# A hybrid decoder trunk on eight cores: mask added by VectorE, keys stacked in halves, new order on every engine

### What is the reference?

```python
z = rms_norm(x, norm_g) @ w_in            # split: aq ak av ag | bq bkv bbg bg | cu cg | mg
# A: 4 heads, two maps each: w = softmax(q0 k0 + mask) - lam * softmax(q1 k1 + mask); oa = w @ v
# B: 8 heads in 2 groups: compressed keys (31 blocks), selected blocks, window; gated sum
sc = einsum(q, k) * scale;  p = softmax(where(key_pos <= qpos, sc, -1e30));  o = p @ v
# C: trailing means over 2, 4, 8, 16 positions, less the token, times c_w
merged = sum_b sigmoid(mg[b]) * ((o_b * silu(gate_b)) @ w_branch[b])
x = x + merged @ w_out
```

### What was edited?

- The mask is no longer a product. DVE adds it: `mx` now reads the map from PSUM, adds `mask` and writes `Pr`; the maximum and the exponential read `Pr`. The wait for a free `Pr` buffer moves from ACT to that addition, and the next B map's product waits for the addition (`masked`), not the exponential.
- B's keys are stored once per group with the high half in one block of 64 rows and the low half in the other, and the query's high and low operands hold the same 64 rows twice, with two heads of one group side by side in their 128 columns. Two products (`both`) then give all four cross terms. Writing them takes four pieces of 64 rows on ACT and on DVE where there were two, and for the keys four where there were two. `csc` likewise.
- `SCHEDULE` and `STREAM` are new from end to end.

```diff
-STREAM = """sw.0 sw.1 bq.0 bq.1 ag.0 ag.1 aq.0 cmp.0 aq.1 bg.0 bg.1 ak.0 cg.0 cg.1 ak.1 mg0.0 mg0.1 mg0.2 ph.0 mg0.3 ph.1 ph.2 ph.3 mg1.0
+STREAM = """sw.0 sw.1 bq.0 bq.1 ag.0 ag.1 cmp.0 aq.0 bg.0 bg.1 aq.1 mg0.0 mg0.1 ak.0 cg.0 cg.1 mg0.2 ak.1 mg0.3 ph.0 ph.1 ph.2 ph.3 mg1.0
...
-        KB_hi, KB_lo = sb("KB_hi", [P, 2, SEQ], F32R, early), sb("KB_lo", [P, 2, SEQ], F32R, early)
+        KB = sb("KB", [P, 2, G, SEQ], F32R, early)
...
+        def keys_of(n, g, t):
+            return KB[rows_of(n), :, g, 2 * t * P:2 * (t + 1) * P].rearrange("p b (t s) -> p t b s", t=2)
+        def queries_of(q, n, g):
+            return q[rows_of(n), AH + 2 * g:AH + 2 * g + 2, :]
...
+                        for g in range(G):
+                            ins = act.activation(keys_of(g, g, t), tr_bank[rows_of(g), :].rearrange("p (t b s) -> p t b s", t=2, b=2), ACT.Copy)
...
-                    if n >= 2:
-                        wait_pt_made(act, pt_jobs[n - 2])
-                    act.activation(Pr[:, n % 2, :], map_bank(a), ACT.Exp, bias=negmax[:, n % 2:n % 2 + 1],
+                    act.activation(Pr[:, n % 2, :], Pr[:, n % 2, :], ACT.Exp, bias=negmax[:, n % 2:n % 2 + 1],
...
-                    dve.tensor_reduce(negmax[:, n % 2:n % 2 + 1], map_bank(a), AX.X, ALU.max, negate=True).then_inc(maxed, 1)
+                    if n >= 2:
+                        wait_pt_made(dve, pt_jobs[n - 2])
+                    elif n == 0:
+                        wait_tr_made(dve, ("rrow", 0))
+                    dve.tensor_tensor(Pr[:, n % 2, :], map_bank(a), mask[:, :], ALU.add).then_inc(masked, 1)
+                    dve.wait_ge(masked, n + 1)
+                    dve.tensor_reduce(negmax[:, n % 2:n % 2 + 1], Pr[:, n % 2, :], AX.X, ALU.max, negate=True).then_inc(maxed, 1)
...
+            def both(o, u, k, stop):
+                pe.matmul(o, Q_hi[:, u, :], k, start=True, stop=False)
+                return pe.matmul(o, Q_lo[:, u, :], k, start=False, stop=stop)
...
-                    three(map_bank(a), (Q_hi[:, uq, :], Q_lo[:, uq, :]), k, True, False)
-                    pe.matmul(map_bank(a), identb[:, :], mask[:, :], start=False, stop=True).then_inc(scores, 1)
+                    if u == "A":
+                        ins = three(map_bank(a), (Q_hi[:, uq, :], Q_lo[:, uq, :]), (KA_hi[:, uk, :], KA_lo[:, uk, :]), True, True)
+                    else:
+                        ins = both(map_bank(a), uq, KB[:, uk, (uq - AH) // 2, :], True)
+                    ins.then_inc(scores, 1)
```

More of the change, by code:

```diff
@@ L16 @@
 WINDOWS = (2, 4, 8, 16)
-STREAM = """sw.0 sw.1 bq.0 bq.1 ag.0 ag.1 aq.0 cmp.0 aq.1 bg.0 bg.1 ak.0 cg.0 cg.1 ak.1 mg0.0 mg0.1 mg0.2 ph.0 mg0.3 ph.1 ph.2 ph.3 mg1.0
-    mg1.1 mg1.2 mg1.3 cu.0 cu.1 mg2.0 mg2.1 mg2.2 mg2.3 av.0 av.1 wb2.0 wb2.1 wb1.0 wb0.0 wb1.1 wb0.1 wo.0 wo.1 wo.2 wo.3""".split()
+STREAM = """sw.0 sw.1 bq.0 bq.1 ag.0 ag.1 cmp.0 aq.0 bg.0 bg.1 aq.1 mg0.0 mg0.1 ak.0 cg.0 cg.1 mg0.2 ak.1 mg0.3 ph.0 ph.1 ph.2 ph.3 mg1.0
+    mg1.1 mg1.2 mg1.3 cu.0 cu.1 mg2.0 mg2.1 mg2.2 mg2.3 wb2.0 av.0 av.1 wb2.1 wb1.0 wb0.0 wb1.1 wb0.1 wo.0 wo.1 wo.2 wo.3""".split()
 ITEM = 2048
@@ L26 @@
 SCHEDULE = """
[L27 to L42, removed]
@@ L43 @@
-    own wo.0, mtr 1, own wo.1, own wo.2, final 0, own wo.3, final 1
+    x 0, split sw 0, x 1, split sw 1, x 2, split sw 2, x 3, split sw 3, kv sw 0, kv sw 1, kv sw 2, split sw 4, x 4, kv sw 3, split sw 5,
+    kv sw 4, x 5, split sw 6, x 6, kv sw 5, own bq.0, split sw 7, x 7, ssq 0, bbg, ssum 0, ssum 1, ownh, osum, ssq 1, own bq.1, qs bq,
+    kv sw 6, consts, sums, kv sw 7, kd sw 0, kd sw 1, qn bq, ks sw 0, ks sw 1, qtr bq, split cmp 0, own ag.0, rdiag, drain bbg, split cmp 1,
+    kd sw 2, split cmp 2, own ag.1, kn sw 0, ks sw 2, kd sw 3, drain ag, ks sw 3, cmp 0, kn sw 1, own aq.0, own bg.0, kn sw 2, qtd bq,
@@ new lines @@
+    gate ag, kn sw 3, ktr sw 0, own bg.1, own aq.1, ktr sw 1, cmp 1, split cmp 3, ktd sw 0, qs aq, ktd sw 1, qn aq, cmp 2, gates, drain bg,
+    rrow, sc 4, cmp 3, mx 4, sc 5, split ak 0, qtr aq, split ak 1, ps 4, qtd aq, mx 5, own mg0.0, cmpd 0, own mg0.1, own cg.0, split ak 2,
+    pt 4, cmpd 1, own cg.1, ps 5, sc 6, mx 6, kv ak 0, xb 0, kv ak 1, ps 6, sc 7, pt 5, own mg0.2, gate bg, ptd 4, pt 6, ptd 5, split ak 3,
+    own mg0.3, sc 8, mx 7, ptd 6, drain mg0, mx 8, split ak 4, kv ak 2, drain cg, gtr bg, ps 7, ps 8, xb 1, kv ak 3, sc 9, pt 7, ptd 7, mx 9,
```

90 lines of the change are left out of this document (55 added, 35 removed).

### Where does the old version spend its time?

How to read it: one execution, slowest core, us unless ns; L and a number is a source line. 1 busy time by engine, 2 the same in 40 slices (tenths; PEclk the granted TensorE clock), 3 DMA queues, 4 the chain that set the end, 5 groups by cost and what they waited for, 6 DMA issues and landing times.

```text
span 201.2 us, 3595 instructions; the slowest of 8 cores (199.7 to 201.2 us)
## 1 busy us (share of the span) xinstructions
PE 192.4 (96%) x1154; PEld 129.5 (64%) x1154; DVE 81.3 (40%) x169; ACT 68.7 (34%) x145; POOL 32.5 (16%) x53
## 2 busy tenths in 40 slices
...
DMA packets 8258, 53.51 MB, mean 266 GB/s; under 512 B 944, under 2 KB 1200, under 8 KB 2224
## 3 DMA queue, kind: packets, MB, share of 16 engines
...
HBM read 53.01 MB, written 0.26 MB: 265 GB/s over the span
## 4 chain that ended last, share of the span: by engine, by line
PE 80%; DMA 11%; SPq 2%; issue 2%; ACT 1%; DVE 1%; POOL 0%; DVEq 0%; ACTq 0%; POOLq 0%
PE PS L1087 11%; DMA ring<-wst 11%; PE PS L1031 8%; PE PS L1095 8%; PE PS L1097 8%; PE PS L1096 8%; PE PS L1255 7%; PE PS L1103 4%; PE PS L1063 4%; PE PS L1036 4%; PE PS L1040 3%; PE PS L1225 2%; PE PS L1238 2%; PE PS L1050 2%; PE PS L1070 2%; PE PS L1081 2%
## 5 line engine op out<-in xcount | busy, mean ns | idle before, releaser
L1031 PE MATMUL PS<-ring,ho 128*64 128x256 f32 x160 | 19.0, 384 | 2.3 <-DMA ring<-wst 1.8
L1087 PE MATMUL PS<-ring,ho 128*64 128x512 f32 x88 | 21.0, 601 | 0.0
L1095 PE MATMUL PS<-kv_hi,hT_hi 128*128 128x512 f32 x48 | 20.5, 426 | 0.0
L502 POOL TENSOR_SCALAR st<-st 128x4 f32<-128x4 f32 (+3 forms) x12 | 3.2, 267 | 105.9 <-DVE st L827 63.1
L1096 PE MATMUL PS<-kv_lo,hT_hi 128*128 128x512 f32 x48 | 19.6, 409 | 0.0
L1097 PE MATMUL PS<-kv_hi,hT_lo 128*128 128x512 f32 x48 | 19.6, 409 | 0.0
L690 ACT ACTIVATE Pr<-PS,st 128x512 f32<-128x512 f32 x12 | 8.2, 688 | 29.3 <-DVE st L911 19.9
L1031 PEld LDWEIGHTS PS<-ring,ho 128*64 128x64 f32 x160 | 11.4, 136 | 9.2 <-issue 5.1
L503 POOL TENSOR_TENSOR st<-st,half_pow 128x4 f32<-128x4 f32 (+3 forms) x12 | 14.0, 1168 | 1.8
L1255 PE MATMUL PS<-WT,xn_sb 128*128 128x256 f32 x64 | 14.1, 381 | 0.0
L1255 PEld LDWEIGHTS PS<-WT,xn_sb 128*128 128x128 f32 x64 | 12.1, 190 | 2.4 <-issue 0.8
...
## 6 DMA issues: line engine op xcount, KB each, us to landing
...
```

Source lines behind the costliest of these rows:

```text
L1031: ins = pe.matmul(bank[rows_(m), 0:HB], ho[:, k, HALO:QH], w[:, o:o + HB], start=k == 0, stop=k == NK - 1)
L1087: ins = pe.matmul(bank[rows_(n), :], ho[:, k, HALO:QH], w[:, o:o + BW], start=k == 0, stop=k == NK - 1)
L1095: pe.matmul(o, s[0], m[0], start=start, stop=False)
```

### What were the times without the change?

| what | value |
|---|---|
| median of 3 runs | 202.55 us (202.19 to 203.41) |
| the profiled execution, its own time | 202.77 us |
| its span, slowest core (6) | 201.2 us |
| PE busy | 192.4 us, 96% |
| DVE, ACT, POOL busy | 81.3, 68.7, 32.5 us |
| loaded | 53.51 MB, mean 266 GB/s |
| other cores' spans | 199.7 to 201.0 us |

### Faster or slower?

Faster: a run takes 2.5% less time than it did.

| | before | after |
|---|---|---|
| median of the runs | 202.79 us (202.19 to 203.41, 4 runs) | 197.83 us (196.75 to 198.03, 4 runs) |
| ratio | | 0.975, 95% interval 0.972 to 0.978 |
| span of the slowest core | 201.2 us | 196.5 us |
| PE busy | 192.4 us | 185.7 us |
| DVE busy | 81.3 us | 90.6 us |

The forecast was 197.3 us (196.1 to 199.5). The size is right to 0.5 us. Three terms behind it are not, and the change's two halves, arithmetic and order, depend on each other in a way that the forecast did not see; the experiments show both.

What follows compares the result with a forecast made beforehand. TensorE, busy 96% of the 201.2 us span, was taken as the bound. Terms -5.11 - 1.17 + 0.65 + 0.36 = -5.27 took 202.77 to 197.5, as median 197.3 us; range 196.1 to 199.5.

Steps and rivals of the forecast that it cites:

- Part 1, products: TensorE's maps: eight B products, twelve mask products and four small csc products go, saving 5.11 us (bounds 0 to 5.11).
- Rival (d): Removed products had filled waits or part of their pace is not theirs; half of 5.11 comes, 199.9 us; chance 0.04.
- Part 2, additions: VectorE's mask additions, 12 x 0.8 = 9.7 us more work, are covered by PE's own work: cost 0.
- The cover at the A maps: A stage: map 0's scaling on VectorE done at 6.9, pt 0 may start at 7.9, leaving 1.0 us to spare.
- rival (c): Every map's addition is exposed on in-order VectorE, 9.7 us against the gain of 5.3: 207.0 us, slower; chance 0.04.
- Part 2, the query in pieces: B's key and query halves written in four pieces of 64 rows where there were two: cost 0, at most 0.5 us.
- 3.7 us of products behind the query's: B stage: PE products the new order puts behind the query's transposes, taken to cover VectorE's and ScalarE's pieces.
- Part 3, the front: Start: bbg and osum between bq.0 and bq.1, VectorE's wait ahead of ag.0 gone; saves 1.17 us (0.5 to 1.2).
- Part 4, the end: Tail: wb2.0 and wb1.0 move earlier, so wb0.0 waits for ScalarE's oA; costs 0.65 us (0 to 1.1).
- Part 5, the order: Rest of the order: four more changes between fp32r and fp32 on PE, costing 0.36 us; late loads no risk.
- What would show it: Signs listed: PE busy about 5 us lower at the same share; wrong if map-stage gaps, low clock outside 30-40, late loads.

Runs made afterwards that it cites:

- order only: Kernel before with only the new SCHEDULE and STREAM, masks and third products kept on TensorE; mean span 198.6 us against 199.7 for before (-1.1).
- old order: Changed kernel with the SCHEDULE and STREAM of before; 203.2 us against 199.7 for before on one core (+3.5), +3.0 on ten cores at a lower clock.
- query first: Changed kernel with VectorE's low half of B's query queued ahead of kn sw 2; mean span 194.3 us against the changed kernel's 194.9; median 197.82 us.
- old tail: Changed kernel with the last part as before: wb2.0 behind av.1, otr ahead of wb1.0; mean span 194.9 us, the same as the changed kernel.
- mask on PE: Changed kernel with the mask as a TensorE product again, maximum and exponential from PSUM; mean span 197.4 us against the changed kernel's 194.9.
- the doubled addition: Changed kernel with each map's mask addition done twice on VectorE; mean span 198.4 us, -1.6 against before, +3.3 against the changed kernel.

### Why was the prediction right, and where not?

Before core 6 against after core 4, the slowest of each, both with a clock drop at the front: 201.2 - 196.5 = 4.7 against 5.27 forecast.

- **Part 1, products (5.11): right.** From order only to after the stages give 3.25 and 0.65 where the products less the new waits make 3.21 and 0.71. Rival (d), half of the products' gain, is out. By the 131 ns of the Trainium skill, "TensorE: Matmul & The Clock Gate", section Back-to-back issue gap, the middle's 4.17 would be 16 x 0.131 + 0.44 = 2.5, an estimate that the trace does not bear out.
- **Part 2, additions (0): right in the time, incomplete in the reason.** An addition takes 0.690 us, the row chosen, and PE waits for none of the twelve. The cover at the A maps was forecast at 1.0 us and is 0.46. The forecast took as harmless that the wait for a free `Pr` buffer moves to the addition, because the old exponential had the same wait. In the new order that is so; in the old one the waits at the maps are 4.0 us. There the outcome is rival (c)'s, slower than before, which had a chance of 0.04 for the new order. But it is not by its mechanism: not each of twelve additions is exposed, at 9.7 in all. Four waits at maps, by the buffer and by what is queued behind a blocked addition, 2.5 us at the pieces and a clock drop make it up.
- **Part 2, the query in pieces ("cost 0, at most 0.5"): wrong.** PE waits 0.96, and 0.6 comes back when the query goes first. The step that failed is "3.7 us of products behind the query's": it counted PE's cover and not what stands ahead on VectorE's queue, kn sw 2 with its 0.97 us of wait for GpSimd. And the pieces are new work, since each half is written twice. A piece of 64 rows is no cheaper: KB's four of 64x512 take 0.688 each, as KB_lo's whole of 128 rows. The Trainium skill, "VectorE: DVE Perf Modes", section Why `tensor_reduce` can't reduce along partition axis, has each row as a pipeline of its own; these rows agree.
- **Part 3, the front (1.17): right in size for this pair of cores, not in its steps.** The first of qtr and ag starts at 39.45 where it was 40.61, -1.16. Over all cores the mean start falls by 1.2 us on those with a clock drop (40.4 to 39.2) and by 1.6 on the others (39.3 to 37.7), which is above the term's range of 0.5 to 1.2. VectorE's wait ahead of ag.0 is gone, as forecast. But bq.1 starts at 30.98 on core 4, not at 29.45: bq.0 waits 2.59 for its load and runs, with osum, at the lowered clock. At the full clock bq.1 starts at 28.6 to 29.7, on five cores behind the wait for GpSimd, which the sum does not have. The drop stayed, as counted, but on two cores of eight and at 27 to 31.
- **Part 4, the end (0.65): the place right, the size low.** The wait is at wb0.0 and for oA, 1.04: oA is written until 179.14, and PE starts only 0.5 us later, a hand-over that the estimate left out. mtr's 0.22 comes on top. What the moved wb2.0 covers, 0.79 of waiting for WT at wx, was not priced.
- **Part 5, the order (+0.36): wrong in sign.** The order saves 0.60 in the middle, against cores of before that wait for no load there; core 4 of before waits 0.58 for one at 48.37, and after's cores do not. Counting the changes of form was too coarse; which of the moved steps saves the 0.60 was not tried.
- **Sum.** +0.96 (Q_lo), +0.39 (oA), +0.22 (mtr) and +0.29 (T at pv 2) make 1.86, against a difference of 0.57 between forecast and profile: the order behind the front is worth 1.29 more than forecast, -0.9 instead of +0.36. Of this 0.9 the middle's 0.60 was seen by itself; the rest is what is left over. The misses cancel in good part: that the sum came out is partly luck.

"What would show it" had PE's share of the span as high as before; it fell from 96% to 94%. It also named a clock below 1.00 outside 30 to 40 us as a sign of being wrong, and that sign came: the drop is at 27 to 31.

Open: why VectorE's last merge waits 0.55 and not 0.20 between its two instructions, which gives mtr's 0.22 (old order, query first and old tail show it too, order only and mask on PE do not); 0.7 of the 3.3 us of the doubled addition; and 0.6 of the old order's 3.9.
